# Half of the last value products moved ahead of the levels, transposes ahead of scores, and alternating quarters in level 5 of a two-layer mixer

## The chip, the cores and the metric

The kernel runs on one core of a Trainium2 chip. The metric is the device time of one execution in microseconds (us), as the median of several runs.

## The reference, cut to what matters

The program computes two layers of a hybrid block over 256 tokens of width 1024 (a gated delta rule, a dilated windowed attention, a gated feed-forward part), and then one block of another kind with a routed expert part. The change touches only the mixer of the two layers. In it the keys of the delta rule make a lower triangular system for each head and each half of the tokens, whose inverse is needed, and the attention has its own queries, keys and values:

```
kb = k * beta[..., None]
a_kk = jnp.where(strict, jnp.einsum('bhnid,bhnjd->bhnij', kb, k) * gamma, 0.0)
tri = a_kk + jnp.eye(C, dtype=f32)
sol = lax.linalg.triangular_solve(tri, rhs, left_side=True, lower=True, unit_diagonal=True)
...
proj = h @ w_in                                   # b_v: the last 512 columns, the attention's values
s = jnp.einsum('nbqhd,nbkhd->nbhqk', qb, kw)      # scores, masked, softmax over three dilations
o = jnp.einsum('nbhqk,nbkhd->nbqhd', p, vw)
```

## The kernel before

All work is ordered by hand. Each engine has one queue that it runs in order, and the engines meet at semaphores (`wait_ge`, `then_inc`). SyncE streams the weights as 512 KB tiles into three slots; ScalarE (ACT) rounds each tile to a high part and VectorE (DVE) makes the low part, and a `product` on TensorE (PE) is three matmuls of high and low parts (L1758 to L1760). In every layer tiles 0 to 25 are multiplied first. The last two value tiles, `T_LATE` = 26 and 27 (heads 4 to 7 of the values, each tile one half of the contraction), are kept in their slots and multiplied later by `late_values`.

Then comes the stage of the change, the same in both layers. TensorE spreads decays into four banks (`bc_done`), of which one is bank 5; ACT and DVE read them and count `bc_act` and `bc_dve`. For each of four heads `by_token` transposes values and keys (L1846), `gram` multiplies the keys with themselves and with the queries (L1925, L1926), DVE turns these into `bp`, level 0's mask and its start of the inverse `uinv` (L2707 to L2713), and ACT copies (L2352 to L2358), with `gram_free` and `tr_act` releasing the banks for heads two further on.

The triangular inverse doubles its block size in seven levels. `transposed(0)` turns `uinv`, ACT copies it into `tinv` (L2400). Level `lev` of 1 to 4 (`WIDE` = 5) works on whole 128x128 units, eight of them in two groups: TensorE multiplies the level's masked blocks (made by POOL and DVE) with `tinv` (L2029), ACT copies the result into `xs` (L2408), TensorE multiplies `uinv` with it (L2039), and DVE subtracts this from `tinv` (L2746). From level 2 on `uinv` is made anew by transposing `tinv` (L1846, ACT's copy L2400). Level 5 works on 32x32 quarters (L2054, then L2065, L2067 and L2072), level 6 on 64x64.

Between these products the attention is threaded through: `score(i)` of head i (L1851, L1852); DVE's `masked(i)` (L2722 to L2726: scale, mask, row maxima); ACT's `weigh(i)` (L2365, L2367: exponentials with sums); DVE's `normed(i)` (L2732 to L2735); TensorE's `values(i)`, which transposes the probabilities of head i - 2 and, for each pair of heads, multiplies them with the values into bank 5 (L1986 to L1990). The late products also go through bank 5, and ACT's L2423 copies them into `vtok`. In level 5 TensorE runs the quarter products (L2054), one late tile, `score(5)`, the other late tile, and the products L2065.

ACT's order in level 1 is: copies of `transposed(0)`, `weigh(0)`, both `xs` copies, `weigh(1)`. DVE's order in each level is `masked(lev)`, the two updates L2746, `normed(lev - 1)`. After level 6 the recurrence, the output projection and the feed-forward part follow on the same queues.

Of the kernel before, what the change touches and what calls it, by code (L numbers as in the profile page):

```python
# [7 lines left out]
ACT = mybir.ActivationFunctionType  # L8
# [6 lines left out]
P = 128  # L15
S = 256
NT = S // P
D = 1024
KD = D // P
# [5 lines left out]
DNH, CONV = 4, 4  # L25
# [21 lines left out]
SLOTS = 3  # L47
# [2 lines left out]
DOWN_LAG = 2  # L50

WIDE, T_STEPS = 5, 2 * 5 + 1

T_LATE = T_WOUT - 2

BC_BANKS = (0, 1, 5, 4)
LAYER_TILES = T_UP + 3 * NP_FF
# [192 lines left out]
def block_program(nc, xt, wtiles, etiles, consts, packa, packf, packb, packp, out):  # L250
    v, a, pl, t = nc.vector, nc.scalar, nc.gpsimd, nc.tensor
    ctx = ExitStack()
    with ctx:
# [17 lines left out]
        def sem(name):  # L271
            return ctx.enter_context(nc.semaphore(name))
# [13 lines left out]
        w_both, w_hi, w_lo = split("w", SLOTS, 1024)  # L286
# [272 lines left out]
        gram_done, gram_used, gram_free = sem("gram_done"), sem("gram_used"), sem("gram_free")  # L559
        tr_done, tr_act = sem("tr_done"), sem("tr_act")  # L560
        tr_free = sem("tr_free")
        bl_ready = sem("bl_ready")
        lev_x, lev_xs, lev_y, lev_t = sem("lev_x"), sem("lev_xs"), sem("lev_y"), sem("lev_t")
        t_ready, u_ready = sem("lev_t_ready"), sem("lev_u_ready")
        rec_pe, rec_act, rec_dve = sem("rec_pe"), sem("rec_act"), sem("rec_dve")
# [1185 lines left out]
        def _(pe):  # L1751
            def tile_in(n):

                pe.wait_ge(lo_ready, n + 1)

            def product(out_, still, moving, first, last):

                t.matmul(out_, still[:, 0], moving[:, 0], start=first, stop=False)  # L1758
                t.matmul(out_, still[:, 0], moving[:, 1], start=False, stop=False)  # L1759
                return t.matmul(out_, still[:, 1], moving[:, 0], start=False, stop=last)  # L1760
# [97 lines left out]
            def layer(l):  # L1858
# [60 lines left out]
                def gram(i):  # L1919

                    if i >= 2:
                        pe.wait_ge(gram_free, l * 4 + i - 1)
                    for c in range(NT):
                        keys = qkn[:, 4 + i, c * P:(c + 1) * P]
                        t.matmul(bank[2 + i % 2][:, c * S:c * S + P], keys, keys, start=True, stop=True)  # L1925
                        mm = t.matmul(bank[2 + i % 2][:, c * S + P:c * S + 2 * P], keys, qkn[:, i, c * P:(c + 1) * P],  # L1926
                                      start=True, stop=True)
                    mm.then_inc(gram_done, 1)
# [11 lines left out]
                for i in range(DNH):  # L1940
                    if BC_BANKS[i] == 5:
                        pe.wait_ge(rope_used, l * 8 + 8)
                    if BC_BANKS[i] == 4:
                        pe.wait_ge(cols_ready, l + 1)
                    both = bank[BC_BANKS[i]]
                    t.matmul(both[:, 0:S], ident[0:64, 32 + i:33 + i].to_broadcast([64, P]), rows[0:64, :],
                             start=True, stop=True)
                    t.matmul(both[:, S:2 * S], ident[0:64, i:i + 1].to_broadcast([64, P]), rows[0:64, :],
                             start=True, stop=True).then_inc(bc_done, 1)
                for i in range(2):  # L1950
                    gram(i)
                for i in range(2, DNH):
                    by_token(i)
                    gram(i)

                def score(i):

                    if i == 0:
                        pe.wait_ge(rope_done, l * 8 + 8)
                    if i < 2:  # L1960
                        pe.wait_ge(gram_free, l * 4 + 3 + i)
                    else:
                        pe.wait_ge(att_sm, l * 8 + i - 1)
                    scores(i, raw[:, 0:4, :], raw[:, 4:8, :], bank[2 + i % 2]).then_inc(att_s, 1)
# [33 lines left out]
                def transposed(n, inverse, ready):  # L1998

                    for g in range(2):  # L2000
                        pe.wait_ge(*ready(g))
                        for u in range(4 * g, 4 * g + 4):
                            mm = transpose(bank[g][:, u % 4 * P:u % 4 * P + P], inverse[:, u, :])
                        mm.then_inc(lev_t, 1)

                def late_values(half):

                    n = T_LATE + half
                    tile_in(l * LAYER_TILES + n)
                    for c in range(NT):  # L2010
                        here = slice(c * P, (c + 1) * P)
                        for i in range(KD // 2):
                            k, both = half * (KD // 2) + i, slice(i * S, (i + 1) * S)

                            mm = product(bank[5][:, c * S:(c + 1) * S], act_both[:, :, k, here], w_both[:, :, n % SLOTS, both],
                                         (k, c) == (0, 0), (k, c) == (KD - 1, NT - 1))
                    mm.then_inc(tile_done, 1)

                pe.wait_ge(bc_act, l * 4 + 4)
                pe.wait_ge(bc_dve, l * 4 + 4)  # L2020
                score(0)
                transposed(0, uinv, lambda g: (u_ready, first_u + g + 1))
                pe.wait_ge(tr_act, l * 4 + 4)
                for lev in range(1, WIDE):
                    pe.wait_ge(bl_ready, l * WIDE + lev + 1)
                    for g in range(2):
                        pe.wait_ge(t_ready, first_t + 2 * (lev - 1) + g + 1)
                        for u in range(4 * g, 4 * g + 4):
                            mm = t.matmul(bank[6 + g][:, u % 4 * P:u % 4 * P + P], bl[:, lev % 2, u, :], tinv[:, u, :],  # L2029
                                          start=True, stop=True)  # L2030
                        mm.then_inc(lev_x, 1)
                    score(lev)
                    if lev > 1:
                        transposed(lev - 1, tinv, lambda g: (t_ready, first_t + 2 * (lev - 1) + g + 1))
                    for g in range(2):
                        pe.wait_ge(u_ready, first_u + 2 * (lev - 1) + g + 1)
                        pe.wait_ge(lev_xs, first_x + 2 * (lev - 1) + g + 1)
                        for u in range(4 * g, 4 * g + 4):
                            mm = t.matmul(bank[g][:, u % 4 * P:u % 4 * P + P], uinv[:, u, :], xs[:, u, :],  # L2039
                                          start=True, stop=True)  # L2040
                        mm.then_inc(lev_y, 1)
                    values(lev)
                transposed(WIDE - 1, tinv, lambda g: (t_ready, first_t + 2 * (WIDE - 1) + g + 1))

# [4 lines left out]
                def packed(i, n):  # L2049
                    return slice(n * i, n * i + n)  # L2050

                for b in (0, 2):
                    for u in range(2 * DNH):
                        mm = t.matmul(bank[6 + b // 2][quarter(b + 1), packed(u, 32)], bp[quarter(b), u, quarter(b + 1)],  # L2054
                                      tinv[quarter(b), u, quarter(b)], start=True, stop=True)
                    mm.then_inc(lev_x, 1)

                pe.wait_ge(att_o, l * 8 + 1)
                late_values(0)
                score(WIDE)  # L2060
                late_values(1)
                pe.wait_ge(u_ready, first_u + 2 * WIDE)
                pe.wait_ge(lev_xs, first_x + 2 * (WIDE - 1) + 1)
                for u in range(2 * DNH):
# [137 lines left out]
        def _(act):  # L2202
# [77 lines left out]
            def layer(l):  # L2280
# [81 lines left out]
                def weigh(i):  # L2362

                    act.wait_ge(att_sm, l * 8 + i + 1)
                    a.activation(prob[:, i, 0:P], prob[:, i, 0:P], ACT.Exp, bias=att_max[:, 2 * i:2 * i + 1],  # L2365
                                 accum_out=att_z[:, 2 * i:2 * i + 1])
                    a.activation(prob[:, i, P:3 * P], prob[:, i, P:3 * P], ACT.Exp,  # L2367
                                 bias=att_max[:, 2 * i + 1:2 * i + 2],
                                 accum_out=att_z[:, 2 * i + 1:2 * i + 2]).then_inc(att_p, 1)
# [32 lines left out]
                first_x, first_y = l * 2 * (LEVELS - 1), l * 2 * (LEVELS - 1)  # L2402
                transposed(0, tinv, t_ready)
                weigh(0)
                for lev in range(1, WIDE):
                    for g in range(2):
                        act.wait_ge(lev_x, first_x + 2 * (lev - 1) + g + 1)
                        a.activation(xs[:, 4 * g:4 * g + 4, :], units(bank[6 + g]), ACT.Copy).then_inc(lev_xs, 1)  # L2408
                    if lev > 1:
                        transposed(lev - 1, uinv, u_ready)  # L2410
                    weigh(lev)
                    values(lev)
                    if lev == 2:
                        refill(T_LATE - 1)
# [4 lines left out]
                    a.activation(xs[rows_, :, 0:32], small(bank[6 + i], rows_, 32), ACT.Copy).then_inc(lev_xs, 1)  # L2419
                weigh(WIDE)  # L2420
                act.wait_ge(tile_done, l * LAYER_TILES + T_WOUT)
                for c in range(NT):
                    a.activation(vtok[:, c, S:2 * S], bank[5][:, c * S:(c + 1) * S], ACT.Copy).then_inc(proj_evac, 1)  # L2423
                for i in range(2):
                    rows_, later = slice(64 * i, 64 * i + 32), slice(64 * i + 32, 64 * i + 64)
                    act.wait_ge(lev_y, first_y + 2 * (WIDE - 1) + i + 1)
# [676 lines left out]
```

## Time and profile before

| | |
|---|---|
| median of 3 runs | 1155.88 us (1154.94, 1155.88, 1163.55) |
| the profiled execution | 1156.21 us |
| its span, first to last instruction | 1154.4 us |
| TensorE busy | 1123.1 us, 97% |
| VectorE, ScalarE, GpSimd busy | 805.0, 703.9 and 60.1 us |
| mean granted TensorE clock | 0.992 |

The span is what the trace covers; the profiled execution took 1.8 us more. A busy TensorE is not one at its peak, since matmuls overlap each other: what counts on it is the distance from one start to the next.

### The profile page before, as it was taken

Reading aid. Unit: us, or ns where it says so; the run is one execution under the profiler, and the core shown is the slowest. Engines: PE = TensorE matmul, PEld = TensorE weight load, DVE = VectorE, ACT = ScalarE, POOL = GpSimd, SP = SyncE. Lnnn points to the kernel's source line nnn. Section 1 sums busy time; section 2 is a strip of 40 time slices with the busy share of each in tenths; the row PEclk is TensorE's granted clock in tenths of the full one; section 3 lists DMA queues with packets and bytes.
Section 4 is the critical chain, followed back from the end, with each engine's and each line's share of the span. In section 5 each row is a group of like instructions: output and inputs, shape, how many; then the busy total and the mean of one; then the engine's idle time right before and its main releaser. Section 6 shows DMA issues by size and latency. Waiting matters only on the chain. (4 is left out here: it accounts for less than half of the span.)

```text
span 1154.4 us, 21318 instructions
## 1 busy us (share of the span) xinstructions
PE 1123.1 (97%) x7884; PEld 1023.4 (89%) x7884; DVE 805.0 (70%) x1312; ACT 703.9 (61%) x1241; POOL 60.1 (5%) x97
## 2 busy tenths in 40 slices
PE   8999999999999999999999999999999998999998
PEld 8998887999999899988889999989999897888886
DVE  5866647777777795574687777785866657568995
ACT  6664665655555776465575555577935446456784
POOL 0002500000000000160030000000000000000000
PEclk9999999999999999999999999999999988999999
DMA  7542103555665454310346555544532225758992
GB/s 259 184 148 91 56 30 119 192 187 177 185 193 182 124 193 147 128 38 19 131 153 201 179 186 181 183 144 147 165 92 91 93 92 186 255 190 284 350 351 79
DMA packets 50665, 184.26 MB, mean 160 GB/s; under 512 B 5665, under 2 KB 5825, under 8 KB 50465
## 3 DMA queue, kind: packets, MB, share of 16 engines
q1 hardware_dynamic: 49680, 180.12, 47.3%
q0 software_dynamic: 912, 3.16, 0.8%
q8 instruction: 47, 0.77, 0.3%
q14 instruction: 26, 0.20, 0.1%
HBM read 182.22 MB, written 1.05 MB: 159 GB/s over the span
## 5 line engine op out<-in xcount | busy, mean ns | idle before, releaser
L2524 DVE TENSOR_TENSOR w<-ring,w 128x1024 fp32r<-128x1024 f32 x240 | 292.8, 1221 | 120.1 <-ACT w L2206 119.8
L1758 PE MATMUL bank<-act,w 128*128 128x256 f32 x1216 | 347.6, 286 | 5.2 <-DVE act L2548 4.3
L1760 PE MATMUL bank<-act,w 128*128 128x256 f32 x1216 | 343.6, 283 | 0.0
L1759 PE MATMUL bank<-act,w 128*128 128x256 f32 x1216 | 343.5, 282 | 0.0
L2206 ACT ACTIVATE w<-ring 128x1024 fp32r<-128x1024 f32 x240 | 252.5, 1053 | 82.5 <-PE bank L1760 66.2
L1758 PEld LDWEIGHTS bank<-act,w 128*128 128x128 f32 x1216 | 232.6, 191 | 9.0 <-issue 6.6
L1759 PEld LDWEIGHTS bank<-act,w 128*128 128x128 f32 x1216 | 232.7, 191 | 2.1
L1760 PEld LDWEIGHTS bank<-act,w 128*128 128x128 f32 x1216 | 232.7, 191 | 0.0
L2828 DVE SCALAR_TENSOR_TENSOR region<-bank,pf,region 128x255 f32<-128x255 f32 (+1 forms) x176 | 84.9, 482 | 36.4 <-ACT region L2481 25.7
L1758 PE MATMUL bank<-w,hid 128*128 128x512 f32 x206 | 81.7, 397 | 0.0
L1759 PE MATMUL bank<-w,hid 128*128 128x512 f32 x206 | 81.5, 395 | 0.0
L1760 PE MATMUL bank<-w,hid 128*128 128x512 f32 x206 | 81.4, 395 | 0.0
L2481 ACT ACTIVATE region<-bank,pf 128x256 f32<-128x256 f32 x88 | 49.4, 562 | 49.1 <-PE bank L1760 44.0
L1758 PE MATMUL bank<-w,act 128*128 128x256 f32 (+1 forms) x208 | 73.3, 352 | 0.0
L1760 PE MATMUL bank<-w,act 128*128 128x256 f32 (+1 forms) x208 | 69.1, 332 | 0.0
L1759 PE MATMUL bank<-w,act 128*128 128x256 f32 (+1 forms) x208 | 69.0, 332 | 0.0
L2491 ACT ACTIVATE hid<-region 128x256 fp32r<-128x256 f32 x42 | 17.5, 417 | 66.8 <-DVE region L2810 66.8
L1760 PEld LDWEIGHTS bank<-w,hid 128*128 128x128 f32 x206 | 38.7, 188 | 9.5
L1758 PEld LDWEIGHTS bank<-w,hid 128*128 128x128 f32 x206 | 38.9, 189 | 7.5
L1759 PEld LDWEIGHTS bank<-w,hid 128*128 128x128 f32 x206 | 38.7, 188 | 7.4
L1758 PEld LDWEIGHTS bank<-w,act 128*128 128x128 f32 x208 | 39.4, 190 | 6.2 <-issue 1.7
L1760 PEld LDWEIGHTS bank<-w,act 128*128 128x128 f32 x208 | 39.4, 189 | 4.0
(450 smaller groups left out, 2032.8 us busy)
## 6 DMA issues: line engine op xcount, KB each, us to landing
ring<-wtiles SPq DMA_DIRECT2D x240, 512.0 KB, 3.5
ring<-etiles SPq DMA_DIRECT2D x33, 512.0 KB, 5.3
act_raw<-etiles SPq DMA_DIRECT2D x33, 512.0 KB, 4.9
sq<-etiles SPq DMA_DIRECT2D x22, 512.0 KB, 5.3
cst<-etiles SPq DMA_DIRECT2D x8, 512.0 KB, 5.1
region<-packp POOLq DMA_DIRECT2D x4, 512.0 KB, 4.1
cst<-consts SPq DMA_DIRECT2D x1, 1348.0 KB, 11.6
x<-xt SPq DMA_DIRECT2D x2, 512.0 KB, 5.8
```

The lines of the kernel that those rows point to most:

```text
L1758: t.matmul(out_, still[:, 0], moving[:, 0], start=first, stop=False)
L1759: t.matmul(out_, still[:, 0], moving[:, 1], start=False, stop=False)
L1760: return t.matmul(out_, still[:, 1], moving[:, 0], start=False, stop=last)
L2206: a.activation(w_hi[:, s, :], ring[:, s, :], ACT.Copy).then_inc(hi_ready, 1)
L2481: a.activation(dst[:, q, :], bank[UP_BANKS[2 * q + w]][:, 0:S], ACT.Identity, scale=pf_("conv", p * 6 + w * 3 + 2), bias=pf_("bias", p * 2 ...
L2491: a.activation(last_hi if late else hid_hi[:, q, :], glu_p[:, q, :], ACT.Copy).then_inc(hi_done, 1)
L2524: v.tensor_tensor(w_lo[:, s, :], ring[:, s, :], w_hi[:, s, :].bitcast(F32), ALU.subtract).then_inc(lo_ready, 1)
L2828: ins = v.scalar_tensor_tensor(dst[:, q, j:], src[:, 0:S - j], pf_("conv", p * 6 + w * 3 + 2 - j), dst[:, q, j:], ALU.mult, ALU.add)
```

## The change

Three edits, in both layers. (1) The late products are cut by tokens instead of by tiles: the first 128 tokens, with both halves of the contraction, are computed among the grams, one block of 12 products in front of `by_token(2)` and one behind the last gram; ACT copies them behind `weigh(0)`, on a new semaphore `late_done`. The second 128 tokens stay in level 5, in the places where the two tiles were. Bank 5 makes two waits necessary: for its decay row to be read, and for the first half's copy before the first head pair's values. (2) The transposes of `uinv` and `tinv` stand ahead of the score that preceded them, at level 0 and in levels 2 to 4. (3) In level 5 the products of the two quarters alternate, where one quarter's eight were followed by the other's eight.

```diff
+                def late_values(c, half):
+                    n, here = T_LATE + half, slice(c * P, (c + 1) * P)
+                    if c == 0:
+                        tile_in(l * LAYER_TILES + n)
+                    for i in range(KD // 2):
+                        k, both = half * (KD // 2) + i, slice(i * S, (i + 1) * S)
+                        mm = product(bank[5][:, c * S:(c + 1) * S], act_both[:, :, k, here], w_both[:, :, n % SLOTS, both],
+                                     k == 0, k == KD - 1)
+                    if c == NT - 1 or half == 1:
+                        mm.then_inc(tile_done if c == NT - 1 else late_done, 1)
                 for i in range(2):
                     gram(i)
+                pe.wait_ge(bc_act, l * 4 + 3)
+                pe.wait_ge(bc_dve, l * 4 + 3)
+                late_values(0, 0)
                 for i in range(2, DNH):
                     by_token(i)
                     gram(i)
+                late_values(0, 1)
...
-                def late_values(half):
-                    n = T_LATE + half
-                    tile_in(l * LAYER_TILES + n)
-                    for c in range(NT):
-                        here = slice(c * P, (c + 1) * P)
-                        for i in range(KD // 2):
-                            k, both = half * (KD // 2) + i, slice(i * S, (i + 1) * S)
-                            mm = product(bank[5][:, c * S:(c + 1) * S], act_both[:, :, k, here], w_both[:, :, n % SLOTS, both],
-                                         (k, c) == (0, 0), (k, c) == (KD - 1, NT - 1))
-                    mm.then_inc(tile_done, 1)
                 pe.wait_ge(bc_act, l * 4 + 4)
                 pe.wait_ge(bc_dve, l * 4 + 4)
+                transposed(0, uinv, lambda g: (u_ready, first_u + g + 1))
                 score(0)
-                transposed(0, uinv, lambda g: (u_ready, first_u + g + 1))
...
-                    score(lev)
                     if lev > 1:
                         transposed(lev - 1, tinv, lambda g: (t_ready, first_t + 2 * (lev - 1) + g + 1))
+                    score(lev)
...
+                    if lev == 4:
+                        pe.wait_ge(proj_evac, l * 16 + 15)
                     values(lev)
...
-                for b in (0, 2):
-                    for u in range(2 * DNH):
+                for u in range(2 * DNH):
+                    for b in (0, 2):
                         mm = t.matmul(bank[6 + b // 2][quarter(b + 1), packed(u, 32)], bp[quarter(b), u, quarter(b + 1)],
                                       tinv[quarter(b), u, quarter(b)], start=True, stop=True)
-                    mm.then_inc(lev_x, 1)
+                        if u == 2 * DNH - 1:
+                            mm.then_inc(lev_x, 1)
                 pe.wait_ge(att_o, l * 8 + 1)
-                late_values(0)
+                late_values(1, 0)
                 score(WIDE)
-                late_values(1)
+                late_values(1, 1)
...
                 transposed(0, tinv, t_ready)
                 weigh(0)
+                act.wait_ge(late_done, l + 1)
+                a.activation(vtok[:, 0, S:2 * S], bank[5][:, 0:S], ACT.Copy).then_inc(proj_evac, 1)
...
                 act.wait_ge(tile_done, l * LAYER_TILES + T_WOUT)
-                for c in range(NT):
-                    a.activation(vtok[:, c, S:2 * S], bank[5][:, c * S:(c + 1) * S], ACT.Copy).then_inc(proj_evac, 1)
+                a.activation(vtok[:, 1, S:2 * S], bank[5][:, S:2 * S], ACT.Copy).then_inc(proj_evac, 1)
```

## Rows read from the trace of the kernel before

**Rows 1.** The page's first part: busy us, share of the span, instructions.

```profile
PE 1123.1 (97%) x7884; PEld 1023.4 (89%) x7884; DVE 805.0 (70%) x1312; ACT 703.9 (61%) x1241; POOL 60.1 (5%) x97
```

**Rows 2.** Table of waits of TensorE: line, releaser, total us, times, longest.

```profile
PE bank L2039 <- ACT region L2400: 1.5, 6, 0.2
```

**Rows 3.** Windows: length, busy us (instructions) of five engines, clock, DMA share, GB/s.

```profile
110.03:113.82 3.79, 2.87 (x24) 2.53 (x23) 3.72 (x10) 3.37 (x13) 0.80 (x1) 1.00 0.02 4
```

**Rows 4.** Timeline of TensorE, layer 0, grams to level 1: start, length, line.

```profile
109.81 0.39 PE L1926 MATMUL bank<-region 128*128 128x128 f32 x2
110.72 0.55 PE L1846 MATMUL bank<-cst,region 128*128 128x128 f32 x3 [0.53 <-ACT region L2355]
...
113.04 0.39 PE L1926 MATMUL bank<-region 128*128 128x128 f32 x2
113.82 0.46 PE L1851 MATMUL bank<-h 64*128 64x128 f32 x2 [0.40 <-ACT region L2358]
...
114.64 0.66 PE L1846 MATMUL bank<-cst,region 128*128 128x128 f32 x4
115.91 0.66 PE L1846 MATMUL bank<-cst,region 128*128 128x128 f32 x4 [0.61 <-DVE region L2713]
116.41 2.01 PE L2029 MATMUL bank<-sq,y 128*128 128x128 f32 x16
```

**Rows 5.** Timeline of TensorE in level 5; 16 records each of L2065, L2067.

```profile
142.11 1.09 PE L2054 MATMUL bank<-sq,region 32*32 32x32 f32 x32
143.13 0.39 PE L1758 MATMUL bank<-w,act 128*128 128x256 f32 x1
...
146.19 0.49 PE L1851 MATMUL bank<-h 64*128 64x128 f32 x2
...
150.10 0.21 PE L2065 MATMUL bank<-sq,region 32*32 32x32 f32 x1
...
150.61 0.19 PE L2067 MATMUL bank<-region,sq 32*32 32x32 f32 x1
```

**Rows 6.** Timelines of DVE and ACT: gram step, weigh, xs copies, value copies.

```profile
112.84 0.42 DVE L2707 TENSOR_TENSOR region<-bank,region 128x256 f32<-128x256 f32 x1
...
117.10 0.39 ACT L2365 ACTIVATE region<-region 128x128 f32<-128x128 f32 x1
...
117.98 1.07 ACT L2408 ACTIVATE sq<-bank 128x512 f32<-128x512 f32 x2
...
150.21 0.66 ACT L2423 ACTIVATE region<-bank 128x256 f32<-128x256 f32 x2 [0.83 <-PE bank L1760]
```

**Rows 7.** Timeline of TensorE in level 3, and the start of level 4.

```profile
127.61 1.95 PE L2029 MATMUL bank<-sq,y 128*128 128x128 f32 x16
129.49 0.48 PE L1851 MATMUL bank<-h 64*128 64x128 f32 x2
...
130.34 1.09 PE L1846 MATMUL bank<-cst,sq 128*128 128x128 f32 x8
131.68 2.05 PE L2039 MATMUL bank<-sq,region 128*128 128x128 f32 x16 [0.25 <-ACT region L2400]
...
133.90 1.95 PE L2029 MATMUL bank<-sq,y 128*128 128x128 f32 x16
```

**Rows 8.** Timelines of ACT and DVE in level 3, and a slowed scaling.

```profile
131.03 1.08 ACT L2400 ACTIVATE region<-bank 128x512 f32<-128x512 f32 x2 [0.81 <-PE bank L1846]
...
122.08 2.00 DVE L2734 TENSOR_SCALAR region<-region 128x128 f32<-128x128 f32 x1
...
130.45 0.56 DVE L2722 SCALAR_TENSOR_TENSOR region<-bank,cst 128x384 f32<-128x384 f32 x1 [1.62 <-PE bank L1852]
...
131.24 0.41 DVE L2726 TENSOR_REDUCE region<-region 128x1 f32<-128x256 f32 x1
132.88 0.69 DVE L2746 TENSOR_TENSOR sq<-sq,bank 128x512 f32<-128x512 f32 x1 [1.23 <-PE bank L2039]
```

**Rows 9.** A window in the routing: columns as in rows 3.

```profile
940.00:960.00 20.00, 19.48 (x110) 17.86 (x109) 14.67 (x53) 9.96 (x17) 0.00 (x0) 0.81 0.51 184
```

More of the change, by code:

```diff
@@ L561, in block_program @@
         tr_free = sem("tr_free")
-        bl_ready = sem("bl_ready")
+        bl_ready, late_done = sem("bl_ready"), sem("late_done")
         lev_x, lev_xs, lev_y, lev_t = sem("lev_x"), sem("lev_xs"), sem("lev_y"), sem("lev_t")
```

## The prediction

> **What bounds the kernel now.** I read the page's busy shares first, then TensorE's table of waits, then the stage that the change touches, in order of time. TensorE works for 97% of the span and every other engine for less [rows 1], so a change pays only by what it takes off TensorE's own sequence: work removed, or time in which its in-order queue stands at a semaphore. The three edits all lie in one stage of each layer, from the keys' products (gram) to the merge of 32-wide blocks (level 5). Of layer 0 this is 103 to 153 us. Layer 1 is the same program: the wait of the second products (L2039) for ACT's copy (L2400) stands six times, three levels in two layers, and sums to 1.5 us [rows 2]. I cost layer 0 and double it.
>
> In that stage TensorE is not dense everywhere. Between the second gram and the first score it works 2.87 of 3.79 us, while the clock is full and the DMA engines move next to nothing [rows 3]; so weights aren't what is late there. The stalls, from where an instruction started against where its predecessor's issue ended [rows 4]: gram(1) ends at 109.81 + 0.22 = 110.03, by_token(2) starts at 110.72, released by ACT's scaled copy (L2355): 0.69. gram(3) ends at 113.04 + 0.22 = 113.26, score(0) starts at 113.82, released by ACT's L2358: 0.56. The second half of the first transposes starts at 115.91, released by DVE's L2713; its own four take 116.41 - 115.91 = 0.50, so the first half, begun at 114.64, was over at 115.14: 0.77. Together **2.02 us of stall** in front of level 1, all of it waiting for short ACT and DVE steps.
>
> **The change, part by part (per layer, plus is later).**
>
> *Half of the late value products goes into the gram section.* In level 5 one block of 24 products, with the changeover to it, takes 146.19 - 143.13 = 3.06 us [rows 5], and there are two. Now there are four blocks of 12. Half of 3.06 is 1.53; each block also pays its own changeover, so at most some 1.7; I take 1.6, as the products are the bulk. Level 5 loses 2 x 3.06 - 2 x 1.6 = **2.9 us**. That is not hidden there: TensorE went through both blocks without a gap and the quarter products queue behind them.
>
> The gram section gains 2 x 1.6 = 3.2 us. The first block stands in front of by_token(2), the second behind gram(3), ahead of the transposes; they fill the three stalls of 2.02. Walked through: block one 110.03 to 111.65; by_token(2), gram(2), by_token(3), gram(3) take 113.26 - 110.72 = 2.54 and end at 114.2 (they no longer wait, as ACT's copies came at their old times); block two ends at 115.8; eight transposes 1.0 to 116.8; score(0) 0.82 to 117.6. Level 1's products started at 116.41, so **+1.2**. The price of the cover: DVE's third gram step (L2707, at 112.84 [rows 6]) now waits for gram(2), which ends some 0.9 later; DVE had just become free, so it slips only about 0.3, and what released the second transposes comes near 116.2, still ahead of 116.3. If it slipped by all of 0.9 the second half would stall 0.5 more. The block's own new wait, for bank 5 (bc_act and bc_dve at 3), has by_token(2) and all that follows on TensorE queued behind it, and ACT and DVE wait for those. It is over before 110.72, since ACT's L2355 stands behind the fourth of these steps in ACT's queue; so it costs 0 to 0.7, and I take 0, as it needs only the third of the four.
>
> *The added ACT copy and score(0) behind the transposes.* This is where I see a new wait. ACT's queue holds, in order: the first transposes' copies, weigh(0), the new copy of token half 0, and the copies xs that level 1's second products need. weigh(0) needs DVE's masked(0), and that needs score(0), which used to be early. From the start of score(0), at 116.8: DVE begins 0.96 later (129.49 to 130.45 in level 3), masked takes 1.20 (130.45 to 131.24 + 0.41) [rows 7, 8]; ACT starts perhaps 0.1 later and weigh takes 117.98 - 117.10 = 0.88; the copy 0.3 (two in 0.66 [rows 6]); an xs copy 0.65 to the product behind it, as L2400 of the same size has from 131.03 to 131.68. So L2039 can start 4.1 after score(0). TensorE's own way there is score(0) 0.82, level 1's products 1.88 (level 3's), score(1) 0.85: 3.6. So **+0.5** in level 1. Bounds: 0 if ACT runs on a little faster, and +2.2 if DVE's masked is held up as its L2734 was, which took 2.00 us for a 128x128 scaling [rows 8]; I stay at 0.5, since the masked rows that I have kept to 1.2 us.
>
> *Transposes ahead of scores in levels 2 to 4.* In level 3 the products take 127.61 to 129.49, the score to 130.34, eight transposes 1.0 to 131.34; L2039 starts at 131.68 [rows 7], held by ACT's L2400 (131.03, with 0.81 idle ahead of it [rows 8]). Stall 0.34. With the score behind the transposes, ACT gets its input 0.85 earlier, and its 0.81 idle says that it is free for it; the copies then run under the score and L2039 starts right behind it: -0.34 in three levels, **-1.0**. What is late next: DVE does masked(lev) ahead of the inverse's update (L2746). The score now starts 1.0 later, 2.88 after the level, so masked ends at 2.88 + 0.96 + 1.20 = 5.04, where the first update finds its input at 3.73 + 1.20 = 4.93 (131.68 to 132.88): it slips 0.1 and is over at about 5.75 (0.69 long), while TensorE needs it at 5.95 (the old level, 127.61 to 133.90 = 6.29, less 0.34). Slack 0.2; if DVE is later by more than that, this term shrinks.
>
> *Level 5 alternates quarters.* The 32 records of L2054 take 143.13 - 142.11 = 1.02 us, 32 ns apart; those of L2065 and L2067, which already alternate between two parts of the array, put 32 records into 150.10 to 150.64, 16 ns apart [rows 5]. So **-0.5**. The first quarter's copies are no longer released half-way; nothing waits for them, as the late products come first. Bounds 0 and -0.5. The Trainium skill (TensorE: Matmul & The Clock Gate, "Wait — 56ns, not 53.3ns?") speaks against this: matmuls never start less than about 25 ns apart, however few their columns. By that the 32 would still take 0.8 us and save 0.2, and the sum for both layers would be 0.6 smaller. L2065's 16 ns don't keep to it, and the row decides.
>
> *The wait at level 4* (first half's copy ahead of its values) is for a copy 20 us old: nothing. In level 5 ACT's two copies become one, but weigh(5) now ends only when the late products are done, so the copy back to uinv (L2427) comes about 0.3 later against L2065. Three transposes and a score stand between L2065 and level 6's products, which need it, and cover that; without them it would cost 0.3.
>
> **Sum.** -2.9 + 1.2 + 0.5 - 1.0 - 0.5 = -2.7 per layer, -5.4 for both. What follows in the layer hangs on TensorE's own sequence, so it moves up as a whole. The profiled run took 1156.21 us, its span 1154.4 and 1.8 around it; it is 0.3 above the median 1155.88, and I take the sum from the median: **1150.5 us**.
>
> **The rivals.**
> 1. *The stall is only handed on* (1152.5, to 1153.9): the transposes' gain isn't had because DVE's masked, now later, holds back the update, or the chain through weigh(0) costs level 1 more. Without the -1.0 the layer gains 1.7: 1152.5. With L2734's 1.7 more on the chain and all the rest: 1.0 per layer, 1153.9. For it: slack of only 0.2, and DVE was held up by 1.7 in this stage once. Against: masked's rows are regular.
> 2. *More hidden than I think* (1149.1): 1.53 per block, and no wait in level 1: -3.4 per layer.
> 3. *The gain is swallowed* (1155.9): what follows is bound by weights that arrive at fixed times. Against: 97% busy, and the DMA engines rest in this stage at 4 GB/s because they are ahead [rows 1, 3].
> 4. *Slower* (1157 or more): the granted clock. It is 1.00 in this stage but 0.81 at 940 to 960 us [rows 9], in the routing; a mean of 0.81 between the levels 1.2 and 2.4 GHz is 38% of the time at the lower, 7.6 us. Everything after the layers comes 5.4 us earlier against whatever decides the clock. It turns the sign from 10.8 us more at the lower level in dense work, as each costs half; that is more than that whole stretch again. Against: the work there stays in its order and distances.
>
> **How the numbers follow.** Forecast 0.70; rival 1 0.17; rival 2 within the forecast's range, 0.05; rival 3 0.05; rival 4 0.03. About 1% (11.6 us) is what a measurement of this kernel tells from no change; the whole sum is under half of it, so "within 1%" has 0.94, faster by more 0.03 (stalls that I don't see would have to go too), slower by more 0.03. The range: from rival 2's 1149.1 less about 1.5 of spread between runs (1154.94 to 1156.21 here, the one of 1163.55 aside) to rival 1's 1153.9 and 0.8 of spread: 1147.5 to 1154.7.
>
> **What the profile after would show.** Level 1's first products (L2029's successor) about 1.2 later than now against gram(0), no stall ahead of by_token(2), of score(0) or of the second transposes; a new wait of about 0.5 of the first L2039 for ACT's xs copy; no wait of L2039 for the transposes' copies in levels 2 to 4, and a level of 5.95 instead of 6.29; the quarter products in 0.5; from their end to L2065 about 4.1 instead of 7.0. A wait of the products for L2746, or a slowed masked(0), would prove rival 1; equal stages and a later wait for weights rival 3.

## The result, and the profile after

Over 22 runs of each kernel the median went from 1155.28 to 1148.92 us (1145.09 to 1161.81 after, 1151.98 to 1167.07 before). The ratio is 0.9928 with a 95% interval of 0.9901 to 0.9954: faster, by 0.72%. The time lies in the range and within the 1% that the prediction called hard to tell from no change, but the gain is clear of no change by its own interval, and larger than the 5.4 us of the forecast. One thing is needed to read the numbers: some executions of every kernel here, the one before included, run a part of the second block at a lower granted clock (a mean of about 0.981 instead of 0.993) and take some 11 us more, so times called "at full clock" are medians of the others, 1147.99 (18 of 22 runs) against 1154.32 (15 of 22): -6.3.

The profiled execution after is one of those: 1159.46 us, span 1157.7, clock 0.981, longer than the profile before, which had full clock. So the page's totals can't be compared, and the stage of the change must be read by itself. Its start hardly moved: the first gram begins at 108.03 instead of 108.15.

First TensorE's waits after (line, releaser, total us, times, longest):

```profile
PE bank L2044 <- ACT sq L2418: 0.7, 2, 0.3
```

This stands where L2039 waited for L2400 six times [rows 2]. The waits of by_token(2) and score(0) for ACT and of the second transposes for DVE [rows 4] are gone from the table too, which lists no wait under 0.15 us. What came in place of them is one wait a layer, for level 1's copies xs. The timeline of TensorE after, from the first gram to level 1 (start, length, line), is the counterpart of [rows 4]:

```profile
108.03 0.49 PE L1926 MATMUL bank<-region 128*128 128x128 f32 x2
...
109.69 0.39 PE L1927 MATMUL bank<-region 128*128 128x128 f32 x2
109.84 0.36 PE L1759 MATMUL bank<-w,act 128*128 128x256 f32 x1
...
111.36 0.49 PE L1847 MATMUL bank<-cst,region 128*128 128x128 f32 x3
...
113.72 0.36 PE L1759 MATMUL bank<-w,act 128*128 128x256 f32 x1
...
115.22 1.28 PE L1847 MATMUL bank<-cst,region 128*128 128x128 f32 x8
116.44 0.49 PE L1852 MATMUL bank<-h 64*128 64x128 f32 x2
...
117.29 2.05 PE L2034 MATMUL bank<-sq,y 128*128 128x128 f32 x16
...
120.52 2.02 PE L2044 MATMUL bank<-sq,region 128*128 128x128 f32 x16 [0.33 <-ACT sq L2418]
```

No bracket (idle time of over 0.15 us) stands before 120.52: both blocks of 12 (1.52 and 1.50 us) and everything between them start without a wait, and the eight transposes are one row. Not all of their wait is gone, though: they take 1.22 to the score where eight take 0.96 in level 3 below, since the second four start some 0.2 late, at 115.85 in a narrower window. They need DVE's last start of the inverse, which ends at 115.38 + 0.42 = 115.80:

```profile
115.38 0.42 DVE L2722 TENSOR_TENSOR region<-cst,region 128x256 f32<-128x256 f32 x1
```

Level 1's products start 9.26 after the first gram, where it was 116.41 - 108.15 = 8.26 before. TensorE before, the first gram, level 1's second products and the transposes behind level 5:

```profile
108.15 0.49 PE L1925 MATMUL bank<-region 128*128 128x128 f32 x2
...
119.19 2.05 PE L2039 MATMUL bank<-sq,region 128*128 128x128 f32 x16
...
151.13 0.55 PE L1846 MATMUL bank<-cst,region 128*128 128x128 f32 x3
```

TensorE after in level 3, for [rows 7]:

```profile
128.41 1.95 PE L2034 MATMUL bank<-sq,y 128*128 128x128 f32 x16
130.20 1.04 PE L1847 MATMUL bank<-cst,sq 128*128 128x128 f32 x8
131.16 0.49 PE L1852 MATMUL bank<-h 64*128 64x128 f32 x2
...
132.01 2.05 PE L2044 MATMUL bank<-sq,region 128*128 128x128 f32 x16
...
134.23 1.95 PE L2034 MATMUL bank<-sq,y 128*128 128x128 f32 x16
```

From one level's products to the next 5.82 instead of 6.29 us, with no wait. Level 5 after, for [rows 5]:

```profile
141.97 0.69 PE L2061 MATMUL bank<-sq,region 32*32 32x32 f32 x32
142.59 0.39 PE L1759 MATMUL bank<-w,act 128*128 128x256 f32 x1
...
144.21 0.48 PE L1852 MATMUL bank<-h 64*128 64x128 f32 x2
...
146.69 0.21 PE L2073 MATMUL bank<-sq,region 32*32 32x32 f32 x1
...
147.72 0.55 PE L1847 MATMUL bank<-cst,region 128*128 128x128 f32 x3
```

The quarters take 0.62 instead of 1.02 to the next product, and the rest of the step 4.10 instead of 6.97. That the second layer does the same shows in level 6's products over both layers (ns, and the first and last time of the line), before and then after:

```profile
L2084 PE MATMUL bank<-sq,region x32: 218/218/267, 152.5 to 535.8; 64*64 64x64 f32 x32
```

```profile
L2092 PE MATMUL bank<-sq,region x32: 218/218/267, 149.0 to 529.1; 64*64 64x64 f32 x32
```

3.5 us earlier in the first layer and 6.7 in the second. The stage, from the first gram to the transposes behind level 5, went from 42.98 (108.15 to 151.13) to 39.69 us (108.03 to 147.72), and in the second layer from 42.99 (490.57 to 533.56) to 39.68 (487.15 to 526.84): -3.3 a layer, -6.6 for both, and that is the gain at full clock. The ratio says 8.3 us; 7 of 22 runs before and 4 of 22 after had the lower clock, and three more of 22 at some 11.5 us each make about 1.6 of it. The median of before in the forecast's table, 1155.88, had three runs behind it.

### The profile page after: what moved, and what is told of

The parts are those of the page before. It is cut to its first block and busy times, and to the rows that moved or that the text cites. A ratio compares the mean times of both kernels' runs of the same rounds, so it can differ in the third digit from the quotient of the medians.

```text
span 1157.7 us, 21318 instructions
## 1 busy us (share of the span) xinstructions
PE 1131.3 (98%) x7884; PEld 1032.2 (89%) x7884; DVE 807.0 (70%) x1312; ACT 703.9 (61%) x1241; POOL 60.1 (5%) x97
## 5 line engine op out<-in xcount | busy, mean ns | idle before, releaser
L1759 PE MATMUL bank<-w,act 128*128 128x256 f32 (+1 forms) x208 | 75.5, 363 | 0.0
L1761 PE MATMUL bank<-w,act 128*128 128x256 f32 (+1 forms) x208 | 70.4, 338 | 0.0
L1760 PE MATMUL bank<-w,act 128*128 128x256 f32 (+1 forms) x208 | 70.4, 338 | 0.0
L1759 PEld LDWEIGHTS bank<-w,act 128*128 128x128 f32 x208 | 40.9, 197 | 6.2 <-issue 1.7
L1761 PEld LDWEIGHTS bank<-w,act 128*128 128x128 f32 x208 | 40.7, 196 | 4.0
```

## The experiments

Three theories, by the letters of the expectations. **A**: TensorE's sequence alone is the gain, some 3.3 us a layer: less late work in level 5, stalls filled in the grams and in levels 2 to 4, less one new wait through ACT. **B**: the three edits pay only together. **C**: part of the gain, or of what the ratio shows, comes from the clock in the second block. "Stage" is the distance just named, in layer 0 of its profile; the medians at full clock are to be held against that of before in the same group of runs: 1154.45 (17 of 35 runs) for the first four, 1153.53 (26 of 35) for the next four, 1153.67 (14 of 19) for the last two. The medians of different groups aren't compared with each other as they stand.

| kernel | median, all | ratio to before, 95% | full clock: median, runs | stage |
|---|---|---|---|---|
| late products only | 1152.69 | 0.9969 (0.9924 to 1.0015) | 1151.62, 7 of 12 | 41.44 |
| transposes only | 1167.83 | 1.0047 (0.9996 to 1.0098) | 1153.18, 3 of 12 | 42.64 |
| quarters only | 1153.98 | 0.9960 (0.9917 to 1.0003) | 1153.17, 10 of 12 | 42.57 |
| whole change again | 1156.85 | 0.9949 (0.9903 to 0.9995) | 1147.87, 5 of 12 | 39.69 |
| ACT's copy later | 1147.39 | 0.9946 (0.9904 to 0.9987) | 1147.04, 9 of 12 | 39.42 |
| all four blocks in the grams | 1155.56 | 0.9969 (0.9922 to 1.0016) | 1145.36, 5 of 12 | 39.35 |
| both blocks first | 1160.89 | 1.0014 (0.9976 to 1.0053) | 1149.97, 4 of 12 | 41.13 |
| whole change, filled | 1149.14 | 0.9933 (0.9898 to 0.9967) | 1149.14, 12 of 12 | 39.69 |
| ACT's copy later, filled | 1147.22 | 0.9923 (0.9893 to 0.9954) | 1147.22, 8 of 8 | 39.42 |
| before, filled | 1154.57 | 0.9988 (0.9962 to 1.0014) | 1154.57, 12 of 12 | 42.99 |

**1. The late products alone** (edits 2 and 3 undone):

```diff
-                transposed(0, uinv, lambda g: (u_ready, first_u + g + 1))
                 score(0)
+                transposed(0, uinv, lambda g: (u_ready, first_u + g + 1))
...
-                    if lev > 1:
-                        transposed(lev - 1, tinv, lambda g: (t_ready, first_t + 2 * (lev - 1) + g + 1))
                     score(lev)
+                    if lev > 1:
+                        transposed(lev - 1, tinv, lambda g: (t_ready, first_t + 2 * (lev - 1) + g + 1))
...
-                for u in range(2 * DNH):
-                    for b in (0, 2):
+                for b in (0, 2):
+                    for u in range(2 * DNH):
```

> The late products are moved and their copy added; the order of scores and transposes and the quarters are as before. Theory A (the time goes where the layers' own TensorE sequence says, term by term): about 1.0 later at level 1's products, no wait of its second products for ACT, 2.9 less in level 5, so 1.8 less per layer and 3.5 less in all, 0.997 of before. Theory B (the three edits pay only together, as the products need the transposes behind them for cover): under 1.5 less in all. Theory C (what the change gains beyond 6.6 us is the TensorE clock, which stays up where it fell before): the gain of this part alone would go well beyond 4 us in runs with the same mean clock.

Stage 41.44, -1.54 (A said 1.8); at full clock -2.8, more than the 1.5 that B allowed. TensorE's timeline of this kernel:

```profile
116.50 1.09 PE L1847 MATMUL bank<-cst,region 128*128 128x128 f32 x8
117.94 2.02 PE L2034 MATMUL bank<-sq,y 128*128 128x128 f32 x16 [0.34 <-ACT sq L2407]
...
120.74 2.05 PE L2044 MATMUL bank<-sq,region 128*128 128x128 f32 x16
...
133.22 2.05 PE L2044 MATMUL bank<-sq,region 128*128 128x128 f32 x16 [0.25 <-ACT region L2407]
```

The transposes' copy is late for level 1's products (0.34, and not in before, where a half of the transposes was over early), and the wait for xs is gone, as score(0) is early again. So the new wait of L2044 doesn't come from the added copy alone, and by experiment 2 below, where L2039 has no bracket, not from the order alone either: it takes both. The waits of levels 2 to 4 are back.

**2. The transposes alone**, in the kernel before:

```diff
-                score(0)
                 transposed(0, uinv, lambda g: (u_ready, first_u + g + 1))
+                score(0)
...
-                    score(lev)
                     if lev > 1:
                         transposed(lev - 1, tinv, lambda g: (t_ready, first_t + 2 * (lev - 1) + g + 1))
+                    score(lev)
```

> Only the transposes stand ahead of the scores. Theory A: at level 0 TensorE now waits for the last mask with nothing to cover it, and level 1's second products start some 1.0 later; levels 2 to 4 are 0.47 shorter each; so 0.4 less per layer, 0.8 less in all. Theory B: as the level 0 stall isn't covered, it eats the whole gain, 0 or slower by up to 1. Theory C: a clock-mediated gain of several us would show here too.

Stage 42.64, -0.34 only; at full clock -1.3 (three runs). TensorE's timeline:

```profile
113.35 0.60 PE L1846 MATMUL bank<-cst,region 128*128 128x128 f32 x4
116.00 0.66 PE L1846 MATMUL bank<-cst,region 128*128 128x128 f32 x4 [2.04 <-DVE region L2713]
116.58 0.49 PE L1851 MATMUL bank<-h 64*128 64x128 f32 x2
```

Levels 2 to 4 gain, but level 0 loses most of it: the second transposes need DVE's last start of the inverse, and without a block in front TensorE stands for 2.04 us, where with score(0) in front it stood for 0.61 [rows 4].

**3. The quarters alone**, in the kernel before (the two loops exchanged, as in the change's last hunk):

```diff
-                for b in (0, 2):
-                    for u in range(2 * DNH):
+                for u in range(2 * DNH):
+                    for b in (0, 2):
```

> Only the quarter products of level 5 alternate. Theory A: 0.62 instead of 1.02 per layer, 0.8 less in all; what lies behind moves up by it. A rival: the products of the late tiles behind them wait for something that doesn't move (the copies of the attention's result), then 0.

Stage 42.57, -0.41; at full clock -1.3, with the two kernels' medians each uncertain by some 0.9. The rows:

```profile
141.68 0.69 PE L2054 MATMUL bank<-sq,region 32*32 32x32 f32 x32
142.30 0.38 PE L1758 MATMUL bank<-w,act 128*128 128x256 f32 x1
```

0.62 us, as in the whole change: this edit stands by itself.

**4. The whole change again**, on the same chip as these three, unchanged code.

> The whole change again, on the same chip as its parts. Theory A: 3.3 less per layer, 6.6 less in all in runs of the same mean clock, more than the sum of the parts (5.1), because the second late block covers the wait that the early transposes have at level 0. Theory C: 8 or more less also among runs of the same mean clock.

-6.6 at full clock, and again a profile at clock 0.981. The parts sum to 1.54 + 0.34 + 0.41 = 2.29 a layer, the whole has 3.29: **1.0 us a layer is had only by two edits together**. Each order alone leaves a hole at level 0 (0.34 in the one, 2.04 in the other) that the other edit's work fills, the second but for some 0.2. So B holds for that 1.0, and A's sequence covers both. C, which wanted 8 or more at full clock, doesn't show.

**5. ACT's copy later**: the new copy of token half 0 behind level 1's copies xs.

```diff
                 weigh(0)
-                act.wait_ge(late_done, l + 1)
-                a.activation(vtok[:, 0, S:2 * S], bank[5][:, 0:S], ACT.Copy).then_inc(proj_evac, 1)
...
                         a.activation(xs[:, 4 * g:4 * g + 4, :], units(bank[6 + g]), ACT.Copy).then_inc(lev_xs, 1)
+                    if lev == 1:
+                        act.wait_ge(late_done, l + 1)
+                        a.activation(vtok[:, 0, S:2 * S], bank[5][:, 0:S], ACT.Copy).then_inc(proj_evac, 1)
```

> The whole change, with ACT's copy of the first half behind level 1's xs copies instead of ahead of them. If the wait of level 1's second products comes from the chain score(0), masked(0), weigh(0), copy, xs (theory A), it shrinks by the copy's 0.28 per layer and 0.6 less than the whole change in all. A rival: the wait is for the masking itself and the copy fits into ACT's idle time, then 0.

ACT of the change first, then ACT and TensorE of this kernel:

```profile
119.04 0.49 ACT L2375 ACTIVATE region<-region 128x256 f32<-128x256 f32 x1
...
119.53 0.36 ACT L2414 ACTIVATE region<-bank 128x256 f32<-128x256 f32 x1
119.79 1.07 ACT L2418 ACTIVATE sq<-bank 128x512 f32<-128x512 f32 x2
```

```profile
119.46 1.06 ACT L2416 ACTIVATE sq<-bank 128x512 f32<-128x512 f32 x2
120.41 0.38 ACT L2419 ACTIVATE region<-bank 128x256 f32<-128x256 f32 x1
```

```profile
119.53 0.59 PE L1853 MATMUL bank<-h 64*128 64x256 f32 x2
120.18 2.02 PE L2044 MATMUL bank<-sq,region 128*128 128x128 f32 x16
```

The copies xs start right behind weigh(0) instead of 0.26 later, L2044 starts 12.22 after the first gram instead of 12.49, and its bracket is gone: 0.27 a layer. The times don't resolve it: against before in its own group this kernel has -6.5 and the whole change -6.6.

**6. All four blocks in the grams**: two in front of by_token(2), two behind the last gram, both copies behind weigh(0), none in level 5.

```diff
                 late_values(0, 0)
+                late_values(0, 1)
...
-                late_values(0, 1)
+                late_values(1, 0)
+                late_values(1, 1)
...
-                late_values(1, 0)
                 score(WIDE)
-                late_values(1, 1)
```

> The whole change, with all of the late products among the grams (the first tokens in front of by_token(2), the second tokens behind the last gram) and none in level 5. Theory A (only the 2.0 us of stalls there can be filled, and level 5 needs a cover of its own): the grams are 2.9 longer, level 5 loses 3.2 and gets a stall of 0.2 to 0.7 between its products and ACT's copies, so 0 to 0.5 slower per layer than the whole change, 0 to 1 in all. The rival (the products are simply cheaper there): about 3 less per layer than the whole change, as one more hidden block would be.

TensorE's timeline of this kernel:

```profile
123.59 1.58 PE L2046 MATMUL bank<-sq,region 128*128 128x128 f32 x12 [0.60 <-ACT sq L2419]
...
149.39 1.11 PE L2091 MATMUL bank<-sq,region 64*64 64x64 f32 x16 [0.45 <-ACT region L2435]
150.44 0.55 PE L1847 MATMUL bank<-cst,region 128*128 128x128 f32 x3
```

To the end of level 5 the stage is 0.34 shorter than the change's (39.35), but then level 6's products wait 0.45 for ACT's copy, which the late products had covered, and level 1's wait is 0.60. To the transposes behind level 6 it is 42.24 against 42.09 (108.03 to 150.12): nothing gained. The two blocks left in level 5 are its cover. The times leave this open: the median of its five runs at full clock is 8.2 below before in its group, their mean 6.8 with 2.1 of uncertainty, against the change's 6.6. But from the first gram of one layer to that of the next, in the traces, it takes 379.28 (108.20 to 487.48) and the change 379.12 (108.03 to 487.15), so the stage doesn't give a faster time.

**7. Both blocks first**: the grams' two blocks both in front of by_token(2).

```diff
                 late_values(0, 0)
+                late_values(0, 1)
                 for i in range(2, DNH):
                     by_token(i)
                     gram(i)
-                late_values(0, 1)
```

> The whole change, with both blocks of the first tokens in front of by_token(2). Theory A (the second block is worth its place because it covers TensorE's wait for DVE's last mask, ahead of the second transposes): this wait comes back with about 1.2, so 1.2 slower per layer and 2.4 in all than the whole change, 4.2 less than before instead of 6.6. The rival (any place among the grams will do): as the whole change.

TensorE's timeline of this kernel:

```profile
114.99 0.60 PE L1847 MATMUL bank<-cst,region 128*128 128x128 f32 x4
117.05 0.66 PE L1847 MATMUL bank<-cst,region 128*128 128x128 f32 x4 [1.46 <-DVE region L2722]
```

Stage 41.13, 1.44 more than the change's; at full clock 3.6 below before in its group, where the change has 6.6. With the same work at another place the change is worth 1.85 a layer instead of 3.29: what the second block does behind the last gram is to cover DVE's last start of the inverse, all but some 0.2 of it.

**8. The whole change, filled**: 16 spare products, which compute nothing, among the thin products of the second block (the step `U_WITHIN` of the taps), and an earlier wait that frees their bank.

```diff
+                        if u == U_WITHIN:
+                            for _ in range(2):
+                                t.matmul(bank[0][:, 0:S], weights[:, 0], cz_hi[:, j, w:w + S], start=True, stop=True)
                         t.matmul(out_, weights[:, 0], cz_hi[:, j, w:w + S], start=first, stop=False)
...
                         pe.wait_ge(st_copied, 2)
+                        pe.wait_ge(u_evac, evacuated(U_DVA + 1))
```

> The whole change, with 16 spare 256-column products, two ahead of each of the eight taps of the second block's step in which four-column products alternate with taps (idle work into a free bank, 1.9 us). What it asks: some runs of every kernel so far are 11 us longer at a mean clock of 0.981, and their profiles show the clock at its lower level from about 855 to 883 us, from this step on. If thin work there lets the clock fall (theory C's mechanism, apart from the change), no run has the 0.981 and all take about 1150; if the fall has another cause, about four runs in ten have it as before, at some 1161.

**9. ACT's copy later, filled**: the edits of experiments 5 and 8 on the change. **10. The kernel before, filled**: the edit of experiment 8 alone, on the kernel before.

> The whole change with the new ACT copy behind level 1's xs copies, and with the 16 spare products in the second block's thin step (work that computes nothing, written to a bank that is overwritten later). If the two are independent: no run at a mean clock of about 0.981, and a time some 0.5 us below that of the kernel with the spare products alone (0.27 per layer), so 1148.5 to 1149, about 6 to 7 us below the runs of the kernel before that keep the full clock. If the fall of the clock comes by chance and not from the thin work, some 4 of 10 runs fall to 0.981 again and take about 11 us more.

> The kernel before with the same 16 spare products and nothing of the change. If thin work lets the clock fall: no run at about 0.981, and 1155 to 1156.5 us in all of them, 1.3 to 1.9 above the runs of the kernel before at full clock; against the filled kernels the change is then worth 6 to 7 us with no clock in the comparison. If the spare products don't matter for the clock: some 4 of 10 runs 11 us longer. If the change itself had a part in the fall, the gap to the filled changed kernel would differ from 6.6 by more than 1.

Windows of the change and of the filled change (length, busy us and instructions of the five engines, granted clock, DMA share, GB/s), over the stretch where the profile of the change has the lower clock:

```profile
855.00:883.00 28.00, 28.00 (x129) 26.66 (x129) 8.11 (x18) 5.02 (x13) 0.00 (x0) 0.51 0.17 55
```

```profile
855.00:883.00 28.00, 28.00 (x235) 26.20 (x234) 14.94 (x33) 11.32 (x30) 0.00 (x0) 1.00 0.26 86
```

TensorE is busy throughout in both, yet does 129 matmuls in the one and 235 in the other (the kernel of experiment 5, which has no spare products, does 234 there in its profile at full clock). None of the 32 runs of the three filled kernels has the lower clock; of the 217 runs of the others, 84 have (39%). The spare products cost some 1 us at full clock (1154.57 against 1153.67 for the kernel before, 1149.14 against 1147.9 for the change). With the fill on both sides the change is worth 1149.14 - 1154.57 = -5.4 across two groups of runs, and with ACT's copy later -7.35 in one group, of which 0.54 by the trace is the copy's: 5.4 to 6.8, around the 6.6 of the stages. The first differs from 6.6 by 1.2, more than the 1 that the expectation took for a sign that the change has a part in the fall, but across groups; the second doesn't. Kernels 9 and 10 both came out below the times on record for them (1148.5 to 1149, 1155 to 1156.5), and kernel 9 lies 1.9 below kernel 8 where 0.5 was expected, again across groups. So C falls as the source of the gain, which stays where no run has the lower clock, though its size is only fixed to about 1 us by these times; the stages in both layers of the filled kernels give 3.3 each (39.69 against 42.99, 39.68 against 42.98). Kernel 9 has the lowest median of all runs: 1147.22 us, no run above 1148.15.

## Why the prediction came out as it did

The step that failed is the one from the sum to the verdict: "About 1% (11.6 us) is what a measurement of this kernel tells from no change", which put 0.94 on "within 1%" as a change too small to show. The runs showed 0.72% with an interval of 0.27% to either side, over 22 runs of each kernel, so a gain of 5 or 7 us does show; the 1% itself had been worked out from no run. The mechanism held, but the sum was also too small, by two terms: *transposes ahead* came to -1.41 a layer instead of -1.0, *grams* to +1.00 instead of +1.2. Per layer, in the order of the forecast's sum:

- *Level 5, -2.9*: from the quarter products to L2065, 6.97 to 4.10, -2.87. A block of 12 with its changeover is 142.59 to 144.21 = 1.62 there, as priced.
- *Grams, +1.2*: +1.00. **Mis-sized**: at 1.6 each the blocks came to 3.2; in the grams they measured 1.52 and 1.50 (a block's last product is followed 0.12 later by the 128-row products of by_token or the transposes, but 0.21 later by the 64-row score in level 5). Of the 2.02 of stalls some 0.2 were left, among the first transposes, which the forecast had at 1.0 and no wait; as much came off by shorter ways, 0.07 into the first block and 0.18 from by_token(2) to the end of gram(3), 2.36 for 2.54. So that 3.02 - 2.02 is just the 1.00 measured is in part luck. DVE's third gram step, which I let slip by 0.3, slipped by 0.06 (4.75 after the first gram at 112.78, before 4.69 at 112.84 [rows 6]), and the wait for bank 5 cost nothing.
- *New wait in level 1, +0.5*: 120.52 - 117.29 = 3.23 from products to products, before 119.19 - 116.41 = 2.78: +0.45. The chain was the one forecast: masked(0) took 117.40 to 118.60 (1.20), weigh(0) 0.9, the copy 0.26, and experiment 5 took the copy's part of it away.
- *Transposes ahead, -1.0*: 6.29 to 5.82, -0.47 in each of three levels, -1.41. **The largest error**: I took away the stall (0.34) and kept eight transposes at 1.0 (130.34 to 131.34), a length put together from four that stood waiting. Unstalled they take 130.20 to 131.16 = 0.96, and they start 1.79 after the level's products where the score started 1.88 after them: 0.34 + 0.04 + 0.09 = 0.47.
- *Quarters, -0.5*: -0.40 (0.62 us from the first of 32 to the next product, 19 ns each, where I took the 16 of L2065 and L2067).

Together -3.23, against -2.7; the other 0.06 lies between level 1's second products and level 2's first (119.19 to 121.25 = 2.06 before, 120.52 to 122.52 = 2.00 after). The stage's -3.29 times two is -6.6 against -5.4. From the median of the three runs that would have been 1149.3.

**The rivals.** *Only handed on* had the right place and fell: one scaling (L2743 of normed) took 2.53 us in level 3, yet DVE stood idle for 0.25 before masked(3), and no L2044 or L2034 has a bracket for an update. DVE after:

```profile
129.08 2.53 DVE L2743 TENSOR_SCALAR region<-region 128x128 f32<-128x128 f32 x1
...
132.12 0.56 DVE L2731 SCALAR_TENSOR_TENSOR region<-bank,cst 128x384 f32<-128x384 f32 x1 [0.25 <-PE bank L1853]
```

It was normed that was stretched, behind the updates, and not the masked on the chain. *More hidden* (1149.1) came nearest in time, but by luck: its 1.53 per block is right in the grams (1.52 and 1.50) and not in level 5 (1.62), its "no wait in level 1" is wrong (+0.45), and it has the transposes at -1.0. Its own terms also sum to -3.5 a layer (-2.7, less 0.5 and 4 times 0.07) and not to -3.4. *Swallowed* fell: level 6 of the second layer is 6.7 earlier, and the times at full clock keep it. *Slower by the clock* named the right danger at the wrong place. The granted clock of 940 to 960 us [rows 9] is 0.74 in the profile after and 0.81 before, but 0.91 against 0.83 in the 20 us behind; what costs 11 us is a fall at 855 us. Runs of the kernel before have the same lower mean clock and longer time (39 of 111), and the spare products took that away there too (0 of 12); that its fall stands at the same step isn't shown, as no profile of it caught one.

## What to carry to other kernels

Work that can go anywhere is worth most in front of the instruction that waits for another engine: the same block of 12 saved 1.4 us a layer more behind the last gram than two heads earlier, and the last of it should stay where a copy needs cover. Price moved instructions from rows that ran unstalled, and price the changeovers of both neighbours. Edits that reorder one queue don't add up: here 1.0 of 3.3 us a layer exists only with both.

## What the chip showed that was not expected

**The lower clock behind a short wait.** In the profile of the change the granted clock goes from 1.00 to 0.50, the level of 1.2 GHz, at 855 us and stays there to 883. TensorE had been at 1.00 in every window from 500 us on, ran 64-column products (L747), waited 0.32 us for ACT and went over to groups of four products of four columns (L664) among three of 256 columns. TensorE's timeline of the change:

```profile
851.24 1.77 PE L747 MATMUL bank<-region 128*128 128x64 f32 x14
...
853.74 0.58 PE L664 MATMUL bank<-cst,region 128*128 128x4 f32 x4 [0.32 <-ACT region L1029]
854.18 0.36 PE L700 MATMUL bank<-hid,w 128*128 128x256 f32 x1
...
854.97 0.48 PE L700 MATMUL bank<-hid,w 128*128 128x256 f32 x1
```

The profile of experiment 4 falls in the same step, from 853.85 on, right behind the same wait. The kernel before, in its profile, goes through the step with the same wait and keeps 1.00, so neither the wait nor the products of four columns bring the fall every time:

```profile
860.40 0.58 PE L663 MATMUL bank<-cst,region 128*128 128x4 f32 x4 [0.32 <-ACT region L1028]
```

With sixteen spare products of 256 columns in that step all of 32 runs kept the full level, and on average over runs they earn more than their 1 us (39% of 11.5 us is 4.5). In the filled change the wait has no bracket any more either:

```profile
853.20 0.58 PE L664 MATMUL bank<-cst,region 128*128 128x4 f32 x4
```

So the runs don't tell whether the added work or the shorter wait ahead of it kept the clock up. The Trainium skill (TensorE: Matmul & The Clock Gate, "Part 1: The HAM clock gate") has the lower level follow on an engine that stood idle; the trace differs: the one wait in the rows ahead of the fall is 0.32 us, and TensorE is shown busy for 28.00 of the 28 us behind it. Why the same program falls in one execution and not in the next, and whether a kernel's own order changes its share (3 to 10 of 12 runs stayed up), the runs leave open.

**Small products closer than stated.** Thirty-two 32x32 products that alternate between two parts of the array took 0.62 us, 19 ns from start to start. The Trainium skill (the same page, "Wait — 56ns, not 53.3ns?") puts the least distance near 25 ns; an estimate by that is 0.8 us for the quarters, 0.2 saved. Two kernels show 0.62, so from a product in one part of the array to one in another it doesn't hold; within one part they stand 39 ns apart (16 in 0.62), and stood 32 ns apart before.
